# Two weight panels opened together in halves between the blocks of x, in an eight-core decoder layer

## The chip, the cores and the metric

The kernel runs on all eight cores of one Trainium2 chip (cores 0 to 3 on one die, 4 to 7 on the other). Its time is the device time of the slowest core, in microseconds (us). Every core runs the same program: it holds the whole token window in feature-major form and finishes 64 of the 512 tokens. No core waits for another.

## What is computed

One layer of a decoder, in float32: a SwiGLU block added with a factor of one half, a mixer (a Mamba-2 scan branch and an attention branch with top-k keys), a second SwiGLU block, and a final RMSNorm. The change touches the first block only:

```python
def rms_norm(x, g):
    y = x * lax.rsqrt(jnp.mean(x * x, axis=-1, keepdims=True) + EPS)
    return y * g

def swiglu(x, w_gate, w_up, w_down):
    return (silu(x @ w_gate) * (x @ w_up)) @ w_down

x = x + 0.5 * swiglu(rms_norm(x, ffn1_norm), ffn1_w_gate, ffn1_w_up, ffn1_w_down)   # x: 512 x 1024, w_gate, w_up: 1024 x 2816
```

## The kernel before

**Numbers in two halves.** A float32 operand is split into a high half that TensorE can multiply in one pass (type fp32r) and the rest, the low half. ScalarE (ACT) makes the high half by a copy, VectorE (DVE) the low half by a subtraction. A product of a weight block and a block of x is then three matmuls of 128x128 by 128x512: high by high (L1382), high weight by low x (L1383), low weight by high x (L1384).

**x.** It is kept as eight blocks of 128 features by 512 tokens in `xT`. ACT scales block k by its gain into `aH[k]` (L818), DVE forms `aL[k]` (L1127). The factor 1/rms is the same for all features of a token, so it is applied behind the product: DVE multiplies the finished product by `rstd` when it takes it out of its bank (`hidden`, L1008).

**Weight panels.** All weights come in panels of 128 x 1024 floats (512 KB), in the order of a list of steps, through a ring of raw buffers that has four slots at this stage. For panel p, SP starts the DMA into its raw slot (`load(p)`, L580), ACT copies it to `wH` (L737, `split_hi`), DVE subtracts into `wL` (L1002, `split_lo`), and TensorE multiplies its eight blocks with the eight blocks of x, 24 matmuls into one bank (`window`, L1382 to L1384). SP may reload a slot once its low half has been made.

**The steps.** `up1 0`, `up1 1`, `sum 0`, `up1 2`, `up1 3` and so on to `up1 43`; even panels belong to the gate, odd ones to the up projection. The `up1` products take the banks 0, 1, 5 and 6 in turn, so `up1 4` may start when DVE has taken `up1 0` out of bank 0, and `up1 5` when `up1 1` is out of bank 1. Every engine walks through the same list and does its part of each step, in order; each engine waits only for counts of semaphores.

**The start.** SP issues x blocks 0 and 1 as one DMA, panel 0, then x blocks 2 and 3, 4 and 5, 6 and 7, then panels 1, 2 and 3 (L583, L580). ACT takes them in this order: `aH[0]`, `wH` of panel 0, `aH[1]` to `aH[7]`, `wH` of panels 1 and 2, then the eight squares of x (`xsq`, L823), then `wH` of panels 3 and 4, a table load and the square root of the sum (L841). DVE follows: the `aL` blocks and the low halves, then seven additions of squares into `sqacc` (L1135), a wait for all six constants (`const_loaded`), the low halves of panels 3 and 4, the reciprocal `rstd` (L1151), and the products of `up1 0` (`gate_s`) and `up1 1` (`up_s`). GpSimd (POOL) starts the six DMAs of small constants (`convc`, `normc`, `dskc`, `pad`, `dt_bias`, `a_log`; L602, L604) after three memsets. Meanwhile TensorE runs 28 matmuls on a tile of ones (`WARM`, L1422), whose results nobody reads.

**The sum over squares.** `sum 0` is a matmul of ones by `sqacc` (L1434) into a bank of its own. It stands between `up1 1` and `up1 2` on TensorE, and waits for the last addition into `sqacc`. Behind it come, one after the other, the square root on ACT, the reciprocal on DVE, and only then the first product can leave its bank.

## Time and profile before

| | us |
|---|---|
| median of 3 runs | 804.85 (804.4 to 820.77) |
| the profiled execution, its own time | 806.38 |
| span of its slowest core (core 7), first to last instruction | 804.6 |
| outside the span | 1.8 |
| TensorE busy in the span | 791.4 (98%) |
| DVE busy | 476.9 (59%) |
| ACT busy | 393.7 (49%) |
| GpSimd busy | 126.0 (16%) |

The start of a row of the timeline is exact; the length of a TensorE row is modelled, and matmuls overlap, so for TensorE the distance from one start to the next is read, not the length. A row of the waits names who came last. Busy shares are averages over very different stages.

### The profile page before, as it was taken

How to read it: one execution, taken by the hardware profiler on the slowest of the kernel's cores; microseconds unless marked ns; L12 is line 12 of the kernel's file. 1: busy time of each engine (PE TensorE's matmuls, PEld its weight loads, DVE VectorE, ACT ScalarE, POOL GpSimd, SP SyncE). 2: the span in 40 equal slices, each digit the busy share in tenths (PEclk: the TensorE clock that was granted, in tenths of full speed). 3: DMA queues.
4: the chain of work that ended last, by engine and by line, in shares of the span. 5: the costliest groups of instructions: out<-in, count | busy, mean ns of one | idle time of the engine just before them, and what ended most of it. 6: DMA issues, size and time to landing. Idle time of an engine off the chain costs nothing.

```text
span 804.6 us, 9616 instructions; the slowest of 8 cores (798.6 to 804.6 us)
## 1 busy us (share of the span) xinstructions
PE 791.4 (98%) x3616; PEld 621.4 (77%) x3616; DVE 476.9 (59%) x620; ACT 393.7 (49%) x523; POOL 126.0 (16%) x139
## 2 busy tenths in 40 slices
PE   8999999999999999999999999999999999999997
PEld 6688888888888888888886777777788786677774
DVE  2843333333333243333498798898876777769982
ACT  3632223232332232222445465778767586578873
POOL 3122112221222100000240122140030022000000
PEclk8999999999999999999999999999999999999998
DMA  8332332223222322232363357544623789999990
GB/s 213 133 117 93 105 96 89 80 103 104 85 96 72 115 79 96 94 99 88 131 187 127 106 183 226 194 131 152 213 80 131 240 284 313 335 323 343 320 340 26
DMA packets 35806, 127.54 MB, mean 159 GB/s; under 512 B 4192, under 2 KB 4512, under 8 KB 35760
## 3 DMA queue, kind: packets, MB, share of 16 engines
q1 hardware_dynamic: 35424, 126.80, 48.1%
q8 instruction: 29, 0.48, 0.3%
q0 software_dynamic: 192, 0.11, 0.2%
q14 instruction: 17, 0.14, 0.1%
q10 hardware_dynamic: 144, 0.02, 0.0%
HBM read 126.64 MB, written 0.26 MB: 158 GB/s over the span
## 4 chain that ended last, share of the span: by engine, by line
PE 92%; DMA 4%; DVE 1%; ACT 1%; issue 1%; SPq 1%; DVEq 0%; ACTq 0%
PE bank L1382 21%; PE bank L1383 21%; PE bank L1384 21%; PE bank L1413 6%; PE bank L1414 6%; PE bank L1410 5%; DMA raw<-w 4%; PE bank L1504 3%; PE bank L1546 1%; PE bank L1571 1%; PE bank L1578 1%; PE bank L1566 1%; PE bank L1528 1%; PE bank L1523 1%; DVE sqacc L1135 1%
## 5 line engine op out<-in xcount | busy, mean ns | idle before, releaser
L1002 DVE TENSOR_TENSOR wL<-raw,wH 128x1024 fp32r<-128x1024 f32 (+1 forms) x207 | 255.7, 1258 | 190.4 <-ACT wH L737 189.1
L737 ACT ACTIVATE wH<-raw 128x1024 fp32r<-128x1024 f32 (+1 forms) x212 | 214.3, 1039 | 68.3 <-PE bank L1384 57.1
L1382 PE MATMUL bank<-aH,wH 128*128 128x512 f32 (+1 forms) x568 | 226.2, 398 | 3.3 <-DVE aL L1127 3.0
L1383 PE MATMUL bank<-aL,wH 128*128 128x512 f32 (+1 forms) x568 | 222.1, 391 | 0.0
L1384 PE MATMUL bank<-aH,wL 128*128 128x512 f32 (+1 forms) x568 | 222.1, 391 | 0.0
L1382 PEld LDWEIGHTS bank<-aH,wH 128*128 128x128 f32 x568 | 107.7, 190 | 32.2 <-DVE aL L1127 4.7
L1383 PEld LDWEIGHTS bank<-aL,wH 128*128 128x128 f32 x568 | 107.7, 190 | 25.1 <-issue 1.4
L1384 PEld LDWEIGHTS bank<-aH,wL 128*128 128x128 f32 x568 | 107.6, 189 | 24.7
L1382 PE MATMUL bank<-hH,wH 128*128 128x512 f32 x176 | 69.8, 396 | 0.0
L1384 PE MATMUL bank<-hH,wL 128*128 128x512 f32 x176 | 69.8, 396 | 0.0
L1383 PE MATMUL bank<-hL,wH 128*128 128x512 f32 x176 | 69.8, 396 | 0.0
L801 ACT ACTIVATE hH<-hid 128x512 fp32r<-128x512 f32 x22 | 13.9, 632 | 113.0 <-POOL hid L652 113.0
L1413 PE MATMUL bank<-wH,aS 128*128 128x512 f32 x152 | 67.4, 443 | 1.3 <-issue 1.3
L1414 PE MATMUL bank<-wL,aS 128*128 128x512 f32 x152 | 60.4, 398 | 0.0
L652 POOL TENSOR_TENSOR hid<-gate_a,up_s 128x512 f32<-128x512 f32 x22 | 28.4, 1292 | 185.7 <-DVE up_s L1008 160.1
L797 ACT ACTIVATE gate_a<-gate_s 128x512 f32<-128x512 f32 x22 | 13.9, 632 | 56.5 <-DVE gate_s L1008 56.5
L1383 PEld LDWEIGHTS bank<-hL,wH 128*128 128x128 f32 x176 | 33.1, 188 | 8.1
L1384 PEld LDWEIGHTS bank<-hH,wL 128*128 128x128 f32 x176 | 33.1, 188 | 8.1
L1382 PEld LDWEIGHTS bank<-hH,wH 128*128 128x128 f32 x176 | 33.1, 188 | 8.1
L1008 DVE TENSOR_TENSOR up_s<-bank,rstd 128x512 f32<-128x512 f32 x22 | 15.2, 691 | 40.0 <-PE bank L1384 40.0
L1413 PEld LDWEIGHTS bank<-wH,aS 128*128 128x128 f32 x152 | 28.8, 190 | 12.1 <-issue 6.9
L904 ACT ACTIVATE yc<-xp,convc 128x512 f32<-128x512 f32 x20 | 16.3, 814 | 44.1 <-DVE xp L1008 42.6
(268 smaller groups left out, 938.3 us busy)
## 6 DMA issues: line engine op xcount, KB each, us to landing
raw<-w SPq DMA_DIRECT2D x221, 512.0 KB, 5.7
raw<-w SPq DMA_DIRECT2D x16, 448.0 KB, 3.2
xT<-xT_in SPq DMA_DIRECT2D x4, 512.0 KB, 12.8
raw<-w SPq DMA_DIRECT2D x2, 444.0 KB, 3.3
raw<-w SPq DMA_DIRECT2D x1, 296.0 KB, 2.7
outT<-xsk SPq DMA_DIRECT2D x2, 128.0 KB, 1.8
convc<-convc POOLq DMA_DIRECT2D x1, 60.0 KB, 8.1
gains<-gains ACTq DMA_DIRECT2D x1, 16.0 KB, 6.0
```

Of the source, the lines that this page charges most:

```text
L652: gp.tensor_tensor(hid[:], gate_a[:], up_s[:], ALU.mult).then_inc(hid_done, 1)
L737: A(wH[SPLIT_OF[p]][:, 0:WIDTH[p]], raw[SLOT_OF[p]][:, 0:WIDTH[p]], ACT.Copy).then_inc(hi_done, 1)
L904: A(yc[n % 3][:], xp[n % 2][:, 3:], ACT.Identity, bias=convc[:, blk, 4:5], scale=convc[:, blk, 3:4])\
L1002: V.tensor_tensor(wL[SPLIT_OF[p]][:, 0:WIDTH[p]], raw[SLOT_OF[p]][:, 0:WIDTH[p]], wH[SPLIT_OF[p]][:, 0:WIDTH[p]].bitcast(F32), ALU.subtrac ...
L1008: return V.tensor_tensor(dst, out_of(step)[:, 0:cols.stop - cols.start], rstd[:, cols], ALU.mult)
L1382: mm(out, h, rh(b), start=first and b == 0, stop=False)
L1383: mm(out, h, rl_(b), start=False, stop=False)
L1384: ins = mm(out, l, rh(b), start=False, stop=last and b == blocks - 1)
L1410: ins = mm(out, halves[:, 2 * k + b].bitcast(F32), raw[SLOT_OF[p]][:, cols], start=k == 0 and b == 0, stop=k == k_last and b == 1)
L1413: mm(out, halves[:, 2 * k + b], wH[SPLIT_OF[p]][:, cols], start=k == 0 and b == 0, stop=False)
L1414: ins = mm(out, halves[:, 2 * k + b], wL[SPLIT_OF[p]][:, cols], start=False, stop=k == k_last and b == 1)
L1504: ins = mm(out[:, j * w_:(j + 1) * w_], tm[n % TM_RING][:, j * P:(j + 1) * P], fold, start=True, stop=True)
```

## The change

- **Order of loads.** SP now issues x block 0, the first half of panel 0 (four of its eight blocks), x block 1, the first half of panel 1, x blocks 2 and 3, x blocks 4 and 5, the second halves of panels 0 and 1, x blocks 6 and 7, then panels 2, 3 and on. Before, these were five DMAs up to the last x blocks; now they are nine, and panel 1 lies ahead of the last x blocks.
- **Order of products.** TensorE multiplies panels 0 and 1 together: for each pair of x blocks c it does both blocks of panel 0 and then both of panel 1 (`opening`), where before panel 0 was finished ahead of panel 1. ACT and DVE make the high and low halves of these two panels in halves, between the x blocks, with semaphores of their own (`first_loaded`, `first_hi`, `first_lo`).
- **The sum.** The matmul of ones by `sqacc` stands behind `up1 2`, not behind `up1 1`.
- **The constants.** GpSimd starts its six constant DMAs after its other setup and after the last x blocks have landed.
- **Warm-up.** 14 matmuls on ones, not 28.
- **Slot 0 and 1 again.** SP reloads the raw slots of panels 0 and 1 (with panels 4 and 5) once all four half panels have their low halves (`first_lo` at 4); before, panel 4 was loaded as soon as the low half of panel 0 was made.
- **Two added waits on DVE.** Before taking out a convolution product, and before `hid2` in the second SwiGLU, DVE waits for an earlier instruction of its own (`conv_done`, `h2lo_done`).

```diff
--- before.py
+++ after.py
@@ -55,7 +55,8 @@
 FAR = 1.0e30
 SLOT = KD * P
 SPLIT_A, SPLIT_B, SPARE = 4, 1, 2
-WARM = 28
+WARM = 14
+OPEN = 2
 
 RAW_SLOTS = [(4, None, None), (SPARE, ("down1", 3 * KD - 1), "spare"), (1, ("logit", PAIRS - 1), "queries"),
              (5, ("pv", 1), "attention"), (1, ("own", "gs1", 3), "own"), (1, ("att", KD // 2 - 1, 1), "values"),
@@ -217,7 +218,7 @@
     SPLIT_BEFORE.append(_last.get(_slots[0]))
     _last[_slots[0]] = _n
     _slots.rotate(-1)
-HI_COUNT = [sum(not whole(q) for q in range(_n + 1)) for _n in range(N_PANELS)]
+HI_COUNT = [sum(not whole(q) for q in range(OPEN, _n + 1)) for _n in range(N_PANELS)]
 
 
 POOL_LOW = table("""
@@ -225,7 +226,7 @@
 """)
 POOL_AT = {s: [q for q in POOL_LOW if POOL_LOW[q] == s] for s in STEPS}
 POOL_LOWS = {PANEL[s] for s in POOL_LOW}
-DVE_COUNT = [sum(not whole(q) and q not in POOL_LOWS for q in range(_n + 1)) for _n in range(N_PANELS)]
+DVE_COUNT = [sum(not whole(q) and q not in POOL_LOWS for q in range(OPEN, _n + 1)) for _n in range(N_PANELS)]
 POOL_COUNT = [sum(q in POOL_LOWS for q in range(_n + 1)) for _n in range(N_PANELS)]
 
 
@@ -253,7 +254,7 @@
     _last[_slots[0]] = _n
     _slots.rotate(-1)
 FIRST_WINDOW = FREED.index(MIX[-1])
-LAP = [SLOT_OF[:n].count(SLOT_OF[n]) for n in range(N_PANELS)]
+LAP = [SLOT_OF[OPEN:n].count(SLOT_OF[n]) for n in range(N_PANELS)]
 
 
 WIDTH = [SLOT] * N_PANELS
@@ -460,7 +461,9 @@
         raw_ready = [sem(f"raw_ready{i}") for i in range(len(FREED))]
         hi_done, lo_done, pool_lo_done, panel_done, aux_done, tok_done = [sem(n) for n in (
             "hi_done", "lo_done", "pool_lo_done", "panel_done", "aux_done", "tok_done")]
-        x_loaded = [sem(f"x_loaded{i}") for i in range(4)]
+        x_loaded = [sem(f"x_loaded{i}") for i in range(5)]
+        first_loaded = [sem(f"first_loaded{i}") for i in range(OPEN * 2)]
+        first_hi, first_lo = sem("first_hi"), sem("first_lo")
         gains_loaded, const_loaded, const_made = sem("gains_loaded"), sem("const_loaded"), sem("const_made")
         ahi_done, alo_done, sq_done, sqacc_done, x_done = [sem(n) for n in (
             "ahi_done", "alo_done", "sq_done", "sqacc_done", "x_done")]
@@ -507,7 +510,9 @@
                 eng.wait_ge(panel_done, PANEL[step] + panels_of(step))
 
         def wait_lo(eng, p):
-            if p in POOL_LOWS:
+            if p < OPEN:
+                eng.wait_ge(first_lo, OPEN * 2)
+            elif p in POOL_LOWS:
                 eng.wait_ge(pool_lo_done, POOL_COUNT[p])
             else:
                 eng.wait_ge(lo_done, DVE_COUNT[p])
@@ -579,11 +584,16 @@
                     wait_product(sp, FREED[SLOT_OF[p]])
                 sp.dma_start(raw[SLOT_OF[p]][:, 0:WIDTH[p]], w[p, :, 0:WIDTH[p]]).then_inc(raw_ready[SLOT_OF[p]], 16)
 
-            for k in range(4):
-                sp.dma_start(xT[:, 2 * k:2 * k + 2], x[:, 2 * k:2 * k + 2]).then_inc(x_loaded[k], 16)
-                if k == 0:
-                    load(0)
-            for p in range(1, N_PANELS):
+            for c in range(4):
+                half = slice(c // 2 * 4 * P, (c // 2 + 1) * 4 * P)
+                if c:
+                    sp.dma_start(xT[:, 2 * c:2 * c + 2], x[:, 2 * c:2 * c + 2]).then_inc(x_loaded[c + 1], 16)
+                for p in range(OPEN):
+                    if c == 0:
+                        sp.dma_start(xT[:, p], x[:, p]).then_inc(x_loaded[p], 16)
+                    if c % 2 == 0:
+                        sp.dma_start(raw[SLOT_OF[p]][:, half], w[p, :, half]).then_inc(first_loaded[OPEN * (c // 2) + p], 16)
+            for p in range(OPEN, N_PANELS):
                 load(p)
             for c in range(2):
                 sp.wait_ge(out_ready, c + 1)
@@ -598,10 +608,6 @@
             gp.memset(ones[:], 1.0).then_inc(const_made, 1)
             gp.memset(epsc[:], EPS).then_inc(const_made, 1)
             gp.memset(sqacc[:], 0.0).then_inc(sqacc_done, 1)
-            for t, name in ((convc, "convc"), (normc, "normc"), (dskc, "dskc"), (pad, "pad")):
-                pool.dma_start(t[:], const[name]).then_inc(const_loaded, 16)
-            for k, name in enumerate(("dt_bias", "a_log")):
-                pool.dma_start(rowc[:, k], const[name].partition_broadcast(P)).then_inc(const_loaded, 16)
             pool.wait_ge(const_made, 2)
             chain.link(gp.memset(ident[:], 0.0))
             chain.link(gp.affine_select(out=ident[:], in_=ident[:], compare_op=ALU.not_equal, fill=1.0, base=0,
@@ -625,6 +631,12 @@
                     h = (2 * (b // REP) + half) * REP + b % REP
                     chain.link(gp.memset(nslope[half * HD:(half + 1) * HD, b:b + 1], -float(2.0 ** (-8.0 * (h + 1) / 16))))
             gp.memset(small[:], 0.0).then_inc(setup_done, 1)
+
+            pool.wait_ge(x_loaded[4], 16)
+            for t, name in ((convc, "convc"), (normc, "normc"), (dskc, "dskc"), (pad, "pad")):
+                pool.dma_start(t[:], const[name]).then_inc(const_loaded, 16)
+            for k, name in enumerate(("dt_bias", "a_log")):
+                pool.dma_start(rowc[:, k], const[name].partition_broadcast(P)).then_inc(const_loaded, 16)
 
             def group_bcast(t, c, g, n=OWN):
                 return t[:, c, g * HG:(g + 1) * HG].unsqueeze(2).to_broadcast([P, HG, n])
@@ -724,7 +736,7 @@
         @block.scalar
         def _(act):
             A = nc.scalar.activation
-            state = {"split": 0}
+            state = {"split": OPEN}
 
             def split_hi(upto):
 
@@ -812,12 +824,15 @@
             act.wait_ge(const_made, 2)
             warm(ACT.Copy)
             act.wait_ge(gains_loaded, 16)
-            for k in range(KD):
-                if k % 2 == 0:
-                    act.wait_ge(x_loaded[k // 2], 16)
-                A(aH[:, k], xT[:, k], ACT.Copy, scale=gains[:, 0, k:k + 1]).then_inc(ahi_done, 1)
-                if k == 0:
-                    split_hi(1)
+            for c in range(4):
+                half = slice(c // 2 * 4 * P, (c // 2 + 1) * 4 * P)
+                for p in range(OPEN):
+                    k = 2 * c + p
+                    act.wait_ge(x_loaded[p if c == 0 else c + 1], 16)
+                    A(aH[:, k], xT[:, k], ACT.Copy, scale=gains[:, 0, k:k + 1]).then_inc(ahi_done, 1)
+                    if c % 2 == 0:
+                        act.wait_ge(first_loaded[OPEN * (c // 2) + p], 16)
+                        A(wH[SPLIT_OF[p]][:, half], raw[SLOT_OF[p]][:, half], ACT.Copy).then_inc(first_hi, 1)
             split_hi(3)
             for k in range(KD):
                 A(xsq[:, k], xT[:, k], ACT.Square).then_inc(sq_done, 1)
@@ -989,7 +1004,7 @@
             V = nc.vector
             chain = Chain(dve, dve_chain)
             STT = V.scalar_tensor_tensor
-            state = {"split": 0, "rounds": 0}
+            state = {"split": OPEN, "rounds": 0}
 
             def split_lo(upto):
 
@@ -1122,12 +1137,17 @@
                     .then_inc(a_ready, 1)
 
             dve.wait_ge(gains_loaded, 16)
-            for k in range(KD):
-                dve.wait_ge(ahi_done, k + 1)
-                STT(aL[:, k], xT[:, k], gains[:, 0, k:k + 1], aH[:, k].bitcast(F32), ALU.mult, ALU.subtract)\
-                    .then_inc(alo_done, 1)
-                if k == 0:
-                    split_lo(1)
+            for c in range(4):
+                half = slice(c // 2 * 4 * P, (c // 2 + 1) * 4 * P)
+                for p in range(OPEN):
+                    k = 2 * c + p
+                    dve.wait_ge(ahi_done, k + 1)
+                    STT(aL[:, k], xT[:, k], gains[:, 0, k:k + 1], aH[:, k].bitcast(F32), ALU.mult, ALU.subtract)\
+                        .then_inc(alo_done, 1)
+                    if c % 2 == 0:
+                        dve.wait_ge(first_hi, OPEN * (c // 2) + p + 1)
+                        V.tensor_tensor(wL[SPLIT_OF[p]][:, half], raw[SLOT_OF[p]][:, half],
+                                        wH[SPLIT_OF[p]][:, half].bitcast(F32), ALU.subtract).then_inc(first_lo, 1)
             split_lo(3)
             for k in range(1, KD):
                 dve.wait_ge(sq_done, k + 1)
@@ -1233,6 +1253,8 @@
                     if n == 0:
                         dve.wait_ge(edges_made, 1)
                         softplus_end()
+                    if n >= 2:
+                        dve.wait_ge(conv_done, n - 1)
                     evac(step, xp[n % 2][:, 3:]).then_inc(xp_ready, 1)
                     top_rounds(ROUNDS[MIX.index(step)])
                 elif kind == "C":
@@ -1337,6 +1359,8 @@
                     V.reciprocal(rstd2[:], rms2[:]).then_inc(rstd2_ready, 1)
                 elif kind == "uturn":
                     u = step[1]
+                    if u >= 2:
+                        dve.wait_ge(h2lo_done, u - 1)
                     dve.wait_ge(gsil_done, u + 1)
                     src = tiled(out_of(step)[:, 0:4 * OWN])
                     V.tensor_tensor(tiled(hid2[u % 2][:, 0:2 * OWN]), src[:, 2:4], tiled(gsil[u % 2][:]), ALU.mult)\
@@ -1370,14 +1394,11 @@
                     for s, count in left(OWNER[p]):
                         pe.wait_ge(s, count)
 
-            def window(step, rh, rl_, blocks, n=T, first=True, last=True, ready=False):
+            def window(step, rh, rl_, blocks, n=T, first=True, last=True):
 
                 p, out = PANEL[step], out_of(step)[:, 0:n]
                 wait_lo(pe, p)
                 for b in range(blocks):
-                    if ready:
-
-                        pe.wait_ge(alo_done, b + 1)
                     h, l = wH[SPLIT_OF[p]][:, b * P:(b + 1) * P], wL[SPLIT_OF[p]][:, b * P:(b + 1) * P]
                     mm(out, h, rh(b), start=first and b == 0, stop=False)
                     mm(out, h, rl_(b), start=False, stop=False)
@@ -1386,6 +1407,21 @@
 
                         ins.then_inc(window_used, 1)
                 ins.then_inc(panel_done, 1)
+
+            def opening(units):
+
+                for c in range(4):
+                    for p in range(OPEN):
+                        pe.wait_ge(first_lo, OPEN * (c // 2) + p + 1)
+                        for b in (2 * c, 2 * c + 1):
+                            pe.wait_ge(alo_done, b + 1)
+                            h, l = wH[SPLIT_OF[p]][:, b * P:(b + 1) * P], wL[SPLIT_OF[p]][:, b * P:(b + 1) * P]
+                            out = out_of(units[p])[:]
+                            mm(out, h, aH[:, b], start=b == 0, stop=False)
+                            mm(out, h, aL[:, b], start=False, stop=False)
+                            ins = mm(out, l, aH[:, b], start=False, stop=b == KD - 1)
+                        if c == 3:
+                            ins.then_inc(panel_done, 1)
 
             def token_block(tile, kk):
 
@@ -1426,10 +1462,18 @@
                 k = step[1] if len(step) > 1 else 0
                 out = out_of(step)
                 enter(step)
-                if kind == "up1":
-                    window(step, lambda b: aH[:, b], lambda b: aL[:, b], KD, ready=k == 0)
+                if kind == "up1" and k == 0:
+                    opening([("up1", p) for p in range(OPEN)])
+                elif kind == "up1" and k >= OPEN:
+                    window(step, lambda b: aH[:, b], lambda b: aL[:, b], KD)
+                    if k == 2:
+
+                        pe.wait_ge(const_made, 2)
+                        pe.wait_ge(sqacc_done, KD)
+                        mm(out_of(("sum", 0))[:], ones[:], sqacc[:], start=True, stop=True).then_inc(aux_done, 1)
+                elif step == ("sum", 0):
+                    continue
                 elif kind == "sum" and k < 3:
-                    pe.wait_ge(const_made, 2)
                     pe.wait_ge(sqacc_done, KD * (k + 1))
                     mm(out[:], ones[:], sqacc[:], start=True, stop=True).then_inc(aux_done, 1)
                 elif kind == "sum":
```

In the engines' programs this looks as follows. On SP, from its first DMA on (`raw_49` is the raw slot of panels 0 and 4, `raw_50` that of panels 1 and 5, `raw_51` and `raw_52` those of 2 and 3); before:

```order
1 L583 DMA xT<-xT_in 128x1024
2 L580 DMA raw_49<-w 128x1024
3 L583 DMA xT<-xT_in 128x1024 x3
4 L580 DMA raw_50<-w 128x1024
5 L580 DMA raw_51<-w 128x1024
6 L580 DMA raw_52<-w 128x1024
7 L580 DMA raw_49<-w 128x1024
```

and now:

```order
1 L593 DMA xT<-xT_in 128x512
2 L595 DMA raw_49<-w 128x512
3 L593 DMA xT<-xT_in 128x512
4 L595 DMA raw_50<-w 128x512
5 L590 DMA xT<-xT_in 128x1024 x2
6 L595 DMA raw_49<-w 128x512
7 L595 DMA raw_50<-w 128x512
8 L590 DMA xT<-xT_in 128x1024
9 L585 DMA raw_51<-w 128x1024
10 L585 DMA raw_52<-w 128x1024
11 L585 DMA raw_49<-w 128x1024
```

The last x blocks (row 8) have moved behind all of panel 1; panel 2 (row 9) has the same 3 MB ahead of it as before.

On TensorE, around the sum; before, behind the last block of panel 1:

```order
47 L1382 MATMUL bank<-aH,wH_54 128x512
48 L1383 MATMUL bank<-aL,wH_54 128x512
49 L1384 MATMUL bank<-aH,wL_58 128x512
50 L1434 MATMUL bank<-sqacc,ones 128x512
51 L1382 MATMUL bank<-aH,wH_55 128x512
```

and now, behind the last block of panel 2 (`wH_55`, `wL_59`):

```order
71 L1403 MATMUL bank<-aH,wH_55 128x512
72 L1404 MATMUL bank<-aL,wH_55 128x512
73 L1405 MATMUL bank<-aH,wL_59 128x512
74 L1473 MATMUL bank<-sqacc,ones 128x512
75 L1403 MATMUL bank<-aH,wH_56 128x512
```

Panel 2's 24 matmuls now stand ahead of the sum, which they stood behind.

## Rows read from the trace of the kernel before

**Rows 1.** Head and part 1 of the page.
```profile
span 804.6 us, 9616 instructions; the slowest of 8 cores (798.6 to 804.6 us)
PE 791.4 (98%) x3616; PEld 621.4 (77%) x3616; DVE 476.9 (59%) x620; ACT 393.7 (49%) x523; POOL 126.0 (16%) x139
```

**Rows 2.** The cores: span and granted clock.
```profile
core 1: 799.4 us, clock 0.995
...
core 7: 804.6 us, clock 0.990
```

**Rows 3.** Timeline of core 7, ACT (start us, us, engine, line, operation).
```profile
7.86 1.06 ACT L737 ACTIVATE wH<-raw 128x1024 fp32r<-128x1024 f32 x1 [0.34 <-DMA raw<-w]
...
13.31 1.33 ACT L818 ACTIVATE aH<-xT,gains 128x512 fp32r<-128x512 f32 x2 [3.78 <-DMA xT<-xT_in]
16.11 1.33 ACT L818 ACTIVATE aH<-xT,gains 128x512 fp32r<-128x512 f32 x2 [1.47 <-DMA xT<-xT_in]
19.02 1.33 ACT L818 ACTIVATE aH<-xT,gains 128x512 fp32r<-128x512 f32 x2 [1.57 <-DMA xT<-xT_in]
...
21.55 1.06 ACT L737 ACTIVATE wH<-raw 128x1024 fp32r<-128x1024 f32 x1 [0.22 <-DMA raw<-w]
22.52 4.26 ACT L823 ACTIVATE xsq<-xT 128x512 f32<-128x512 f32 x8
26.68 1.99 ACT L737 ACTIVATE wH<-raw 128x1024 fp32r<-128x1024 f32 x2
```

**Rows 4.** Timeline of core 7, TensorE.
```profile
14.87 0.79 PE L1382 MATMUL bank<-aH,wH 128*128 128x512 f32 x1 [2.98 <-DVE aL L1127]
...
22.98 0.40 PE L1383 MATMUL bank<-aL,wH 128*128 128x512 f32 x1
...
28.14 0.39 PE L1384 MATMUL bank<-aH,wL 128*128 128x512 f32 x1
29.40 1.10 PE L1434 MATMUL bank<-sqacc,ones 128*128 128x512 f32 x2 [0.87 <-DVE sqacc L1135]
29.93 0.80 PE L1382 MATMUL bank<-aH,wH 128*128 128x512 f32 x1
30.57 0.40 PE L1383 MATMUL bank<-aL,wH 128*128 128x512 f32 x1
```

**Rows 5.** Timeline of core 7, DVE.
```profile
29.17 2.35 DVE L1002 TENSOR_TENSOR wL<-raw,wH 128x1024 fp32r<-128x1024 f32 x2
31.44 3.35 DVE L1151 RECIPROCAL rstd<-rms 128x512 f32<-128x512 f32 x1
34.82 0.69 DVE L1008 TENSOR_TENSOR gate_s<-bank,rstd 128x512 f32<-128x512 f32 x1
...
39.20 1.54 DVE L1002 TENSOR_TENSOR wL<-raw,wH 128x1024 fp32r<-128x1024 f32 x1 [3.09 <-ACT wH L737]
```

**Rows 6.** Timeline of core 1, ACT, the same stretch.
```profile
16.24 1.06 ACT L737 ACTIVATE wH<-raw 128x1024 fp32r<-128x1024 f32 x1 [0.34 <-DMA raw<-w]
17.47 1.06 ACT L737 ACTIVATE wH<-raw 128x1024 fp32r<-128x1024 f32 x1 [0.17 <-DMA raw<-w]
...
26.45 0.69 ACT L841 ACTIVATE rms<-bank,epsc 128x512 f32<-128x512 f32 x1 [0.55 <-PE bank L1434]
```

**Rows 7.** Windows of core 7 (stretch: us, busy and count of PE, PEld, DVE, ACT, POOL, PEclk, DMA share, GB/s).
```profile
1.00:7.00 6.00, 5.96 (x28) 5.96 (x29) 0.00 (x0) 1.69 (x3) 5.34 (x14) 1.00 0.79 192
7.00:10.00 3.00, 3.00 (x28) 3.00 (x28) 1.80 (x2) 2.19 (x3) 1.91 (x18) 1.00 0.97 204
14.00:20.00 6.00, 5.13 (x12) 3.65 (x12) 3.05 (x5) 2.96 (x6) 0.00 (x0) 0.50 0.91 280
```

**Rows 8.** DMA issues: queue, KB each, median us from issue to landing.
```profile
raw<-w SPq DMA_DIRECT2D x221, 512.0 KB, 5.7
...
rowc<-a_log POOLq DMA_DIRECT2D x1, 16.0 KB, 11.3
```

**Rows 9.** Timeline of core 7, GpSimd: issue of the last constant.
```profile
4.28 0.56 POOL L604 DMA_DIRECT2D rowc<-a_log  x1
```

## The prediction

> **What bounds the kernel now.** I read the head of the page first: TensorE is busy for 98% of a span of 804.6 us [rows 1]. What can be saved is idle time of TensorE, and work of others that stands in its way. The cores do not wait for each other, so I then compared them: core 1 ends at 799.4 and core 7 at 804.6 [rows 2]. The timelines of ACT show where they part. Call S the moment at which ACT starts the high half of panel 2. On core 7 S is 21.55 and on core 1 17.47, 4.1 us earlier [rows 3, 6]. The square root follows 8.98 us after S on core 1 (26.45 - 17.47) and starts 1.13 after the sum's matmul, which is at 29.40 on core 7, so 7.85 after S; 29.40 + 1.13 - 21.55 is 8.98 again [rows 4, 6]. A start that is 4.1 us earlier became a span that is 5.2 us shorter. So whatever the first 30 us save reaches the end, one for one or slightly better; behind the sum TensorE hardly waits.
>
> In these 30 us the chain on core 7 is: the loads arrive one behind the other, x blocks 2 and 3 at 13.31, 4 and 5 at 16.11, 6 and 7 at 19.02, panel 2 at 21.55; then eight squares on ACT with seven additions behind them on DVE; then the sum at 29.40, before which TensorE waited 0.87 [rows 3, 4]. TensorE meanwhile waited for x (2.98 us before 14.87), ran panel 0 piece by piece, and had only its second matmul on panel 1 at 22.98, though panel 1's 24 matmuls need no more than x and their weights. At full clock starts lie (28.14 - 22.98) / 22 = 0.2345 us apart, so a panel is 24 x 0.2345 = 5.63 us [rows 4]. The sum costs 30.57 - 0.23 - 29.40 = 0.94 us of TensorE [rows 4].
>
> **The sum, on core 7.** Before, panel 2 ends at 29.40 + 0.94 + 5.63 = 35.97, which is S + 14.42. After this point both kernels have the same work left. I work out when the new one has done the opening, panel 2 and the sum.
>
> Arrivals. The last x blocks now have 2.5 MB ahead of them, as panel 1 had before. Panel 1 landed before panel 2 by about the 1.23 us that lie between the two on core 1 (17.47 - 16.24), so at 21.55 - 1.23 = 20.3 [rows 3, 6]. The constants no longer share these DMA engines. The trace does not show their price alone, so I bound it. Panel 0 landed by 7.86 and the next x pair at 13.31, 5.45 us for 512 KB, while the two next pairs took 2.80 and 2.91 [rows 3]: at most 5.45 - 2.86 = 2.6 us went to the constants. Panel 4's load, which before was issued at about 10 and now waits for all four halves, also leaves. Nine DMAs in place of five can cost something; the nearest row is a gap of 1.23 between landings, and I take no more than 1 us lost in all. The bounds are 2.6 earlier and 1.0 later. I take 0.8 earlier, the middle of the two: x blocks 6 and 7 land at 19.5.
>
> The opening. From landing to the first matmul on a block it takes ACT and DVE 14.87 - 13.31 = 1.56 us [rows 3, 4]. Then 12 matmuls are left (two blocks of two panels): 19.5 + 1.56 + 12 x 0.2345 = 23.87. The earlier groups of 12 (2.81 us each) fit between the arrivals. The second half of panel 1 lands about where the last x blocks did, 19.0 - 0.8 = 18.2. Its two halves on ACT and DVE are half of 1.06 and of 1.18, about 1.2 with the wait, so the six matmuls on it run from 19.4 to 20.8 and are done before 21.06.
>
> S, panel 2, sum. ACT has two copies of 0.67 behind the last landing: S = 19.5 + 1.33 = 20.83; panel 2 lands at 20.75, in time. Its low half is ready at S + 1.06 + 1.2 = 23.1, before the opening ends. So panel 2 runs from 23.87 to 29.50. The squares are ready at S + 7.85 = 28.7, hidden behind it. The 0.87 us of waiting is gone, and the sum ends at 29.50 + 0.94 = 30.44. The gain is 35.97 - 30.44 = 5.5 us. With the bounds of the arrivals it is 3.7 (1.0 later) and 7.3 (2.6 earlier).
>
> What is late next. Panel 3 needs its low half: DVE makes it behind the additions, from S + 7.62 (29.17 - 21.55) on, 1.18 us, so at 29.6 [rows 5], under 30.44 with 0.8 to spare. `up1 4` needs bank 0, which DVE empties at 34.82 + 0.69 = 35.51, so 6.11 after the sum's start; TensorE needs it at 0.94 + 5.63 = 6.57. Panel 5 is ready at 39.20 + 1.54, 11.34 after the sum's start, and is needed at 12.2 [rows 5]. These slacks of 0.5 and 0.9 us were over 5 us before, since panel 2 stood behind the sum. I cost them at nothing, but they are thin.
>
> The rest. Constants: GpSimd issues six DMAs of 0.56 us behind the last x landing, so the last at 19.5 + 2.8 = 22.3 [rows 9]. DVE waits for all six ahead of panel 3's low half, at 28.5: there are 6.2 us to land. Behind this wait stand the low halves of panels 3 and 4 and the reciprocal, and TensorE waits for all three. It is a real exposure, but the DMA engines have only panels 2 to 5 left then. The reload of slot 0: issued at about 19.5 and landing 5.7 us later at the median [rows 8], 25.2; ACT wants it at S + 6.1 = 26.9. The two added waits on DVE are for its own earlier instructions: nothing. The 14 warm-up matmuls: TensorE does nothing else then; they end by about 7.0, since 28 of the 56 records lie before it [rows 7], and the first product comes at about 9.1: a half panel takes half of 1.06 on ACT and half of 1.18 on DVE from the 7.86 of the trace on. All 28 cost nothing before either, so only the clock counts.
>
> **The clock.** Of 28 matmul records in the six us to 7.0, and again 28 in the three us from 7.0 to 10.0, the rate of the warm-up doubled at about 7.0 [rows 7]. From 14 to 20, behind the wait of 2.98 us, the granted clock was 0.50 (1.2 GHz), with 12 matmuls in 5.13 us, 0.43 each against 0.2345 [rows 4, 7]. In that stretch it cost nothing, as TensorE was ahead of x and the squares. The same behind the last x blocks would now be on the path. The Trainium skill (TensorE: Matmul & The Clock Gate, section HAM oscillation — how this bites in real kernels) says that matmuls in bursts with DMA waits between them can find the lower clock again at each burst, which speaks against this change and against the shorter warm-up. By that rule every one of the opening's 48 matmuls would run at 1.2 GHz; by the row above only those behind a long wait do. I hold with the row: the slow start at 9.1 makes its first 12 matmuls last 5.1 us and so fills the wait for x blocks 2 and 3, and the later waits are under 2 us.
>
> **The rivals.**
> 1. The lower clock falls late in the opening. The low stretch of core 7 held 12 matmuls [rows 7]. Each costs 0.43 - 0.235 = 0.195 more, 2.3 us in all: gain 3.2, time 801.7. For it: 0.50 was granted in this stretch. Against: the waits shrink.
> 2. Given back behind the sum. If panel 4 lands 12 us after its issue, at 31.5, ACT's square root comes at 31.5 + 1.04 + 1.28 = 33.8 in place of 30.6, and the thin slack of bank 0 (0.5) lets 2.7 through: gain 2.8, time 802.1. Against: the median of 5.7.
> 3. It does not do what it says: the x blocks land later than panel 1 did, as all eight cores pull more small pieces. At 2.5 us later than 20.3 the gain is 5.5 - 3.3 = 2.2: 802.7.
> 4. Arrivals much earlier, by 2.6 and the clock high: gain 7.3, time 797.6.
> 5. Slower: the clock stays at 1.2 GHz through the whole opening and into panel 2. From 9.1 on 48 matmuls at 0.43 end at 29.7, panel 2 at full clock at 35.4, the sum at 36.3: already 0.3 later than before. That is the point from which it decides. If panel 2 runs low too, 24 x 0.195 = 4.7 more: 5.0 slower, 809.9. For it: the shorter warm-up and the gap to 9.1. Against: on core 7 the clock came back while TensorE was busy; by 22.98 starts lie 0.2345 apart [rows 4].
> 6. The constants hold DVE: they land more than 11.3 us after their issue, as the last one did before [rows 8]. Issued at 22.3, it lands at 33.6, panel 3's low half at 34.8, against 35.97 before: still 1.2 gained, time 803.7. It needs 12.5 us to cross to slower.
>
> **The numbers.** The profiled execution took 806.38, of which 804.6 is the span of core 7. With 5.5 less that execution would have taken 800.9. The median of the runs shown is 804.85, 1.5 below it, so the forecast is 804.85 - 5.5 = 799.4. The other late cores have the same chain, and core 1 was 5 us ahead, so the slowest core stays one of the late ones. Chances: forecast 0.55 (its own range 797.6 to 801.2); rival 1, 0.15; rival 2, 0.07; rival 3, 0.06; rival 4, 0.07; rival 5, 0.04 and rival 6, 0.03; the rest, 0.03, for what I did not see. The range reaches to rivals 1 to 3, and takes in rival 4's bound with a little for the spread between runs: 796.8 to 803.4. A measurement of this kernel tells about 2% (16 us) from no change; no case above comes near it on either side, so within 2% has 0.98, and 0.01 is left for each side.
>
> **What would show it.** Right: panel 0's and panel 1's matmuls alternate in sixes; the last x blocks' copies start at about 19.5 on the slowest core; the first matmul of panel 2 stands 4.4 us behind that landing; the sum starts with hardly any wait, 5.6 us later; panel 3 follows at about 30.4 without idle time. The arrivals are wrong if x blocks 6 and 7 land later than 20.3. Rival 1 or 5 is right if PEclk is 0.50 in windows past 19 us and starts there lie 0.43 apart. Rivals 2 and 6 show as idle time of TensorE at `up1 3` or `up1 4`, released by DVE. The forecast as a whole is wrong if the sum ends earlier by 5 us but the span does not follow.

## The result, and the profile after

The changed kernel took 800.73 us (median; 800.02 to 864.02), the kernel before 804.39 us in the same session (803.81 to 820.77). The ratio is 0.9955, with a 95% interval of 0.9943 to 0.9967: a gain of 3.7 us (2.7 to 4.6), far within 2%. The forecast was a gain of 5.5. The direction and the range held; of the forecast gain a third is missing. "Undisturbed" below leaves out the executions, most of them on the second chip used, in which some cores were granted a mean TensorE clock of about 0.97 or less and the time was over 808 us.

The head and part 1 of the page, after:

```profile
span 799.5 us, 9600 instructions; the slowest of 8 cores (794.5 to 799.5 us)
PE 785.1 (98%) x3588; PEld 616.6 (77%) x3588; DVE 476.9 (60%) x622; ACT 394.1 (49%) x525; POOL 126.2 (16%) x139
```

TensorE's busy time fell by 6.3 us [rows 1]. Between four and five of them are the warm-up, which filled the windows up to 10.0 before [rows 7] and now ends at 5.9 (8.40 - 2.52, below). The share, 98%, says nothing about the change; the first 32 us do. Slowest and fastest core (span, granted clock), against [rows 2]:

```profile
core 1: 794.5 us, clock 0.997
...
core 6: 799.5 us, clock 0.991
```

Both ends moved by about 5. The profiled execution took 801.2 against 806.38, a gain of 5.2 for this pair; the medians are the better measure of the whole, and the traces of where it comes from.

ACT on core 6, the slowest (start, us, operation, in brackets the idle time ahead and what ended it), against [rows 3]:

```profile
4.73 0.72 ACT L832 ACTIVATE aH<-xT,gains 128x512 fp32r<-128x512 f32 x1 [2.01 <-DMA gains<-gains]
6.99 0.63 ACT L835 ACTIVATE wH<-raw 128x512 fp32r<-128x512 f32 x1 [1.54 <-DMA raw<-w]
10.86 0.72 ACT L832 ACTIVATE aH<-xT,gains 128x512 fp32r<-128x512 f32 x1 [3.24 <-DMA xT<-xT_in]
11.74 0.63 ACT L835 ACTIVATE wH<-raw 128x512 fp32r<-128x512 f32 x1 [0.16 <-DMA raw<-w]
12.97 2.11 ACT L832 ACTIVATE aH<-xT,gains 128x512 fp32r<-128x512 f32 x3 [0.59 <-DMA xT<-xT_in]
...
18.22 1.34 ACT L832 ACTIVATE aH<-xT,gains 128x512 fp32r<-128x512 f32 x2 [0.60 <-DMA xT<-xT_in]
19.48 1.06 ACT L749 ACTIVATE wH<-raw 128x1024 fp32r<-128x1024 f32 x1
20.45 4.26 ACT L838 ACTIVATE xsq<-xT 128x512 f32<-128x512 f32 x8
```

Read the bracketed waits: the last x blocks landed at 18.22, which is 1.3 us earlier than my 19.5, so the end of the loads was better than forecast. The beginning was worse: x block 1, which is a 256 KB load of its own now, came at 10.86, and ACT stood still for 3.24 us for it. S, the start of panel 2's high half, is 19.48.

TensorE on core 6, against [rows 4]:

```profile
8.40 0.51 PE L1420 MATMUL bank<-aH,wH 128*128 128x512 f32 x1 [2.52 <-DVE wL L1149]
8.98 0.40 PE L1422 MATMUL bank<-aH,wL 128*128 128x512 f32 x1
12.42 0.80 PE L1420 MATMUL bank<-aH,wH 128*128 128x512 f32 x1 [3.05 <-DVE aL L1145]
13.01 0.63 PE L1421 MATMUL bank<-aL,wH 128*128 128x512 f32 x1
...
25.23 0.40 PE L1422 MATMUL bank<-aH,wL 128*128 128x512 f32 x1
25.46 0.39 PE L1403 MATMUL bank<-aH,wH 128*128 128x512 f32 x1
...
30.85 0.40 PE L1405 MATMUL bank<-aH,wL 128*128 128x512 f32 x1
31.09 1.02 PE L1473 MATMUL bank<-sqacc,ones 128*128 128x512 f32 x2
31.55 0.79 PE L1403 MATMUL bank<-aH,wH 128*128 128x512 f32 x1
32.18 0.40 PE L1404 MATMUL bank<-aL,wH 128*128 128x512 f32 x1
```

Three products at 8.4 to 9.4, a wait of 3.05, and then no further wait: from 12.42 TensorE works through to the opening's end at 25.46, panel 2 and the sum. The sum at 31.09 follows panel 2's last matmul by 0.24, with no bracket: nothing waits there any more. It costs 32.18 - 0.235 - 31.09 = 0.86 us, and the work behind it starts at about 31.95. Before, this point was 35.97 on core 7 (the end of panel 2, by the prediction's sum), so 4.0 are gained here, and the forecast was 5.5.

Windows of core 6 (columns as in [rows 7]):

```profile
8.00:10.00 2.00, 0.97 (x3) 0.48 (x3) 0.35 (x1) 0.00 (x0) 0.00 (x0) 1.00 1.05 235
10.00:12.00 2.00, 0.00 (x0) 0.00 (x0) 0.39 (x1) 0.98 (x2) 0.00 (x0) 0.73 0.91 299
12.00:14.00 2.00, 1.58 (x4) 1.30 (x5) 1.34 (x3) 1.41 (x3) 0.00 (x0) 0.50 1.03 418
14.00:16.00 2.00, 2.00 (x7) 1.54 (x5) 1.86 (x3) 1.57 (x4) 0.00 (x0) 0.50 1.02 292
16.00:18.00 2.00, 2.00 (x7) 1.58 (x6) 1.72 (x3) 1.33 (x3) 0.00 (x0) 0.56 0.58 230
18.00:20.00 2.00, 2.00 (x10) 1.64 (x9) 1.36 (x3) 1.78 (x3) 1.49 (x3) 1.00 0.88 193
```

In the empty stretch from 10 to 12 the granted clock fell, and it was 0.50 (1.2 GHz) until just before 18. There are four, seven and seven records in two us each at that level, against ten in the last window (a record that crosses the edge of a window is counted on both sides). From 12.42 to 25.46 are 45 matmuls; at full spacing (0.2345) they take 10.55 us, and they took 13.04. The 2.5 us between are the low clock: the 12 matmuls that start from 12.42 to 17.28 take 5.28 us (to 17.70) in place of 2.81.

Core 6 is not alone. Seven of the eight cores, all but core 1, have such a stretch in their opening. On cores 3, 4 and 7 it cost next to nothing: x block 1 had come by 8.2 there, TensorE still waited 0.2 to 0.7 us for x blocks 2 and 3 behind the slow matmuls, and the opening ended at 22.0 to 22.3. Core 5 shows that a single long wait is not needed; behind one of 2.58 us and three products came one of 1.66, and the next matmuls were slow:

```profile
11.05 0.80 PE L1420 MATMUL bank<-aH,wH 128*128 128x512 f32 x1 [1.66 <-DVE aL L1145]
```

DVE on core 6, against [rows 5]:

```profile
22.51 4.68 DVE L1155 TENSOR_TENSOR sqacc<-xsq,sqacc 128x512 f32<-128x512 f32 x6
27.10 2.35 DVE L1017 TENSOR_TENSOR wL<-raw,wH 128x1024 fp32r<-128x1024 f32 x2
32.87 3.35 DVE L1171 RECIPROCAL rstd<-rms 128x512 f32<-128x512 f32 x1 [3.42 <-ACT rms L856]
36.26 0.69 DVE L1023 TENSOR_TENSOR gate_s<-bank,rstd 128x512 f32<-128x512 f32 x1
```

The additions end at about 27.1, four us ahead of the sum. The wait has changed sides: DVE now stands 3.42 us for the root of the sum, while TensorE goes on. `gate_s` empties bank 0 at 36.95, 5.9 us after the sum's start, and TensorE had no idle time there.

### The profile page after: what moved, and what is told of

Read it like the earlier page. It is cut to its first block, busy times and chain, and to the rows that moved or that the text cites. A ratio compares the mean times of both kernels' runs of the same rounds, so it can differ in the third digit from the quotient of the medians.

```text
span 799.5 us, 9600 instructions; the slowest of 8 cores (794.5 to 799.5 us)
## 1 busy us (share of the span) xinstructions
PE 785.1 (98%) x3588; PEld 616.6 (77%) x3588; DVE 476.9 (60%) x622; ACT 394.1 (49%) x525; POOL 126.2 (16%) x139
## 4 chain that ended last, share of the span: by engine, by line
PE 97%; DMA 1%; DVE 0%; ACT 0%; issue 0%; SPq 0%; DVEq 0%; ACTq 0%
PE bank L1403 21%; PE bank L1404 21%; PE bank L1405 21%; PE bank L1449 7%; PE bank L1450 6%; PE bank L1446 6%; PE bank L1548 3%; PE bank L1590 1%; DMA xT<-xT_in 1%; PE bank L1615 1%; PE bank L1622 1%; PE bank L1572 1%; PE bank L1610 1%; PE bank L1567 1%; PE bank L1420 1%; PE bank L1431 1%
## 5 line engine op out<-in xcount | busy, mean ns | idle before, releaser
L1017 DVE TENSOR_TENSOR wL<-raw,wH 128x1024 fp32r<-128x1024 f32 (+2 forms) x205 | 253.2, 1258 | 188.6 <-ACT wH L749 187.3
L749 ACT ACTIVATE wH<-raw 128x1024 fp32r<-128x1024 f32 (+2 forms) x210 | 212.1, 1038 | 66.4 <-PE bank L1405 56.9
L1403 PE MATMUL bank<-aH,wH 128*128 128x512 f32 (+1 forms) x552 | 218.2, 395 | 0.0
L1404 PE MATMUL bank<-aL,wH 128*128 128x512 f32 (+1 forms) x552 | 214.8, 389 | 0.0
L1405 PE MATMUL bank<-aH,wL 128*128 128x512 f32 (+1 forms) x552 | 214.8, 389 | 0.0
L1403 PEld LDWEIGHTS bank<-aH,wH 128*128 128x128 f32 x552 | 104.1, 189 | 26.0 <-issue 3.0
L1404 PEld LDWEIGHTS bank<-aL,wH 128*128 128x128 f32 x552 | 104.1, 189 | 24.5 <-issue 1.4
L1405 PEld LDWEIGHTS bank<-aH,wL 128*128 128x128 f32 x552 | 104.1, 189 | 23.8
```

Source lines behind the costliest of these rows:

```text
L749: A(wH[SPLIT_OF[p]][:, 0:WIDTH[p]], raw[SLOT_OF[p]][:, 0:WIDTH[p]], ACT.Copy).then_inc(hi_done, 1)
L1017: V.tensor_tensor(wL[SPLIT_OF[p]][:, 0:WIDTH[p]], raw[SLOT_OF[p]][:, 0:WIDTH[p]], wH[SPLIT_OF[p]][:, 0:WIDTH[p]].bitcast(F32), ALU.subtrac ...
L1403: mm(out, h, rh(b), start=first and b == 0, stop=False)
L1404: mm(out, h, rl_(b), start=False, stop=False)
L1405: ins = mm(out, l, rh(b), start=False, stop=last and b == blocks - 1)
```

## The experiments

I had two questions: which part of the change gives what, and where the missing 1.6 us of the opening went. The kernel before measured 804.4 to 804.7 (undisturbed) on both chips. For single us I also use the mean over the spans of the eight cores, in undisturbed executions: 800.6 before, 796.7 after (797.1 on the second chip). Single executions of one kernel differ in this mean by about 1 us, so differences of 0.5 from five executions are weak.

**The sum alone.** The kernel before, with only the sum moved behind panel 2.

```diff
+                    if k == 2:
+                        pe.wait_ge(const_made, 2)
+                        pe.wait_ge(sqacc_done, KD)
+                        mm(out_of(("sum", 0))[:], ones[:], sqacc[:], start=True, stop=True).then_inc(aux_done, 1)
+                elif step == ("sum", 0):
+                    continue
```

> The kernel before with one edit: the matmul of ones by sqacc stands behind panel 2, not behind panel 1. Theory (the sum's place alone is worth what the wait ahead of it was): panel 2 starts at 28.4 on a core like core 7, ends at 34.0, the sum at 35.0, against 35.97: 1.0 us faster than before, 803.4. Rival (the two parts of the change are only worth something together, as the sum's chain on ACT and DVE then runs late): no gain, 804.4, with idle time of TensorE at up1 4, released by DVE.

Measured: 803.98, ratio 0.9993 (0.9984 to 1.0002); the mean span is 799.55 against 800.63. So 0.7 to 1.1 us, the wait of 0.87 and no more. TensorE on its core 2:

```profile
34.38 0.39 PE L1384 MATMUL bank<-aH,wL 128*128 128x512 f32 x1
34.61 1.02 PE L1435 MATMUL bank<-sqacc,ones 128*128 128x512 f32 x2
```

The sum stands directly behind panel 2, as in the changed kernel, but panel 2 itself ends only at 34.6, since the old opening ended at 28.99.

**Everything but the sum.** The changed kernel, with the sum back behind panel 1.

```diff
-                    if k == 2:
-                        pe.wait_ge(const_made, 2)
-                        pe.wait_ge(sqacc_done, KD)
-                        mm(out_of(("sum", 0))[:], ones[:], sqacc[:], start=True, stop=True).then_inc(aux_done, 1)
-                elif step == ("sum", 0):
-                    continue
                 elif kind == "sum" and k < 3:
+                    pe.wait_ge(const_made, 2)
```

> The changed kernel with the sum back behind panel 1. Theory: TensorE is through the opening before the squares are ready, so it waits for them until 7.85 us behind S (S is when ACT starts the high half of panel 2), and panel 2 comes behind that: 1.5 to 2.5 us slower than the changed kernel on its late cores, 802.4. Rival (the slack behind the sum is the limit): the sum's chain starts earlier, so the time is the changed kernel's, 800.4.

Measured: 804.98, ratio 1.0007 (0.9999 to 1.0016). Neither figure: the whole gain is gone. TensorE on core 1:

```profile
26.63 2.04 PE L1472 MATMUL bank<-sqacc,ones 128*128 128x512 f32 x2 [4.21 <-DVE sqacc L1155]
27.68 1.42 PE L1403 MATMUL bank<-aH,wH 128*128 128x512 f32 x1
28.90 0.63 PE L1404 MATMUL bank<-aL,wH 128*128 128x512 f32 x1
```

and its windows:

```profile
24.00:26.00 2.00, 0.00 (x0) 0.00 (x0) 1.69 (x4) 1.98 (x4) 0.00 (x0) 1.00 0.42 166
26.00:28.00 2.00, 1.37 (x3) 0.83 (x3) 2.00 (x3) 1.20 (x1) 0.00 (x0) 0.63 0.01 2
28.00:30.00 2.00, 2.00 (x5) 1.24 (x4) 1.32 (x2) 1.27 (x2) 0.00 (x0) 0.52 0.65 213
30.00:32.00 2.00, 2.00 (x10) 1.59 (x10) 2.00 (x1) 0.70 (x1) 0.00 (x0) 1.00 0.59 211
```

The opening ended early, here at 22.4 (26.63 - 4.21), and TensorE then waited for the squares, which come 7.85 us behind S wherever S is (26.63 - 18.79 on this core). On four cores it waited 3.9 to 4.2 us and on the others 1.3 to 2.6. Behind the long waits the granted clock was low: the sum took 2.04 or 1.58 us on those four cores and 1.10 on the others, and panel 2 began slowly. The sum's place and the rest of the change are worth 0.7 and nothing alone, and 3.7 together: the new opening saves time only if something other than the sum stands in the stretch it frees. The rest holds the order of the loads, the order of the products, the constants, the warm-up, the later reload of slots 0 and 1 and the two added waits; only the constants and the warm-up were also run by themselves, so the shares of the others are not shown.

**The warm-up.** 28 matmuls on ones in place of 14 (`WARM = 28`), nothing else.

> The changed kernel with 28 warm-up matmuls in place of 14. Theory (the low clock on the late cores comes from the idle time between the short warm-up and x block 1, and its 13 slow matmuls are on the path): granted clock 1.00 or hardly any stretch at 0.50 behind 12 us, opening done up to 2.5 us earlier on the late cores, 798.5. Rival (x block 1 lands so late on those cores that the clock falls anyway, or what counts is only when the block lands): 800.4, with the stretch at 0.50 still there.

Measured: 800.49, ratio 0.9942 (0.9930 to 0.9954), so the rival's figure and not the theory's; the mean span is 796.18, 0.55 under the changed kernel's, while the slowest core gained nothing clear. Windows of its core 0 and, in a second fence, of its core 1:

```profile
10.00:14.00 4.00, 3.66 (x18) 2.53 (x17) 2.66 (x4) 2.49 (x4) 0.00 (x0) 1.00 0.99 387
```

```profile
14.00:18.00 4.00, 3.90 (x10) 3.14 (x11) 3.15 (x5) 2.27 (x4) 0.00 (x0) 0.57 0.93 294
```

Seven of the eight cores now had no window at 0.50, where seven had one in the trace of the changed kernel; core 1 still had one, and the slowest core sets the time. Its x block 1 had come by 8.07. The wait ahead of its slow matmuls was one of 2.00 us, for x blocks 2 and 3:

```profile
14.10 0.48 PE L1420 MATMUL bank<-aH,wH 128*128 128x512 f32 x1 [2.00 <-DVE aL L1145]
```

So the theory had the clock right and its price wrong. In the traces of all kernels here with the new opening, a stretch at 0.50 stands in the opening of six to eight cores with 14 warm-up matmuls, also where x block 1 comes early, and of one or two cores with 28.

**The constants at the start again.** GpSimd issues its six constants ahead of its setup, as before; the wait for the last x blocks is gone.

```diff
+            for t, name in ((convc, "convc"), (normc, "normc"), (dskc, "dskc"), (pad, "pad")):
+                pool.dma_start(t[:], const[name]).then_inc(const_loaded, 16)
...
-            pool.wait_ge(x_loaded[4], 16)
```

> The changed kernel with the six constant DMAs back at the start of GpSimd's program. Theory (the opening is bound by TensorE's own 45 matmuls behind x block 1, so the last x blocks have some 2.9 us to spare): the last x blocks land 1 to 2.6 us later and the time hardly moves, 800.4 to 801.4, unless x block 1 is delayed too. Rival (the constants stood in the way of the x blocks, and taking them away is the gain): 802.5 to 803.

Measured: 801.82, ratio 0.9961 (0.9947 to 0.9974): 1.1 slower than the changed kernel, and 1.3 by the mean span (798.03), between the two expectations. ACT on its core 7:

```profile
20.41 1.33 ACT L830 ACTIVATE aH<-xT,gains 128x512 fp32r<-128x512 f32 x2 [3.34 <-DMA xT<-xT_in]
```

The last x blocks landed at 19.2 to 20.4 on half of the cores, against 18.4 at the latest in the changed kernel. Six loads that DVE does not need before 25 us cost over 1 us when they run beside the first loads. I had bounded this at up to 2.6 and taken 0.8.

**The changed kernel once more,** unaltered, on the second chip.

> The changed kernel once more, as a standard on the chip of the runs beside it. Every theory expects 800.4 and a ratio of 0.9955.

Measured: ratio 0.9990 (0.9943 to 1.0038); undisturbed 801.14 against 804.66, so 3.5; the mean span is 797.1. The late x block 1 is there too; ACT on its core 2:

```profile
7.43 0.63 ACT L835 ACTIVATE wH<-raw 128x512 fp32r<-128x512 f32 x1 [2.56 <-DMA raw<-w]
10.64 0.72 ACT L832 ACTIVATE aH<-xT,gains 128x512 fp32r<-128x512 f32 x1 [2.59 <-DMA xT<-xT_in]
```

**x blocks 0 and 1 in one load of 512 KB, at the head.**

```diff
-                    if c == 0:
-                        sp.dma_start(xT[:, p], x[:, p]).then_inc(x_loaded[p], 16)
+                    if c == 0 and p == 0:
+                        sp.dma_start(xT[:, 0:2], x[:, 0:2]).then_inc(x_loaded[0], 16)
...
-                    act.wait_ge(x_loaded[p if c == 0 else c + 1], 16)
+                    act.wait_ge(x_loaded[0 if c == 0 else c + 1], 16)
```

> The changed kernel with x blocks 0 and 1 as one DMA of 512 KB, ahead of the first halves of panels 0 and 1, as they were before. Theory (the small pieces at the start are what makes x block 1 late: 8 to 10.9 us, against 6.8 before): x block 1 is there by 7, TensorE has its first 12 matmuls in one piece from about 9.5 on, no wait of 3 us inside them, and the late cores gain 1 to 2 us: 799. Rival (the DMA engines are simply slow in the first microseconds, whatever the pieces): the four pieces are complete at the same time as in the changed kernel, so 800.4.

Measured: ratio 0.9962 (0.9909 to 1.0014); undisturbed 799.86, 1.3 under the changed kernel on the same chip, and 1.0 by the mean span (796.0). ACT copied x block 1 at 7.5 to 9.0.

**That, and 28 warm-up matmuls.**

> The edit of the run before with 28 warm-up matmuls too. If the clock and the late x block 1 are two separate costs, the gains add up: 798.5, opening done at about 22.5 on every core, which is the last x blocks' landing and 4.4 us. If the warm-up alone already holds the clock, there is nothing to add: the time of the run with 28 warm-up matmuls, 800.1.

Measured: ratio 0.9987 (0.9938 to 1.0035), too wide to tell; undisturbed 798.39, from five executions of twelve, hence the repeat below. Windows of its core 6:

```profile
12.00:16.00 4.00, 4.00 (x19) 3.12 (x18) 3.80 (x7) 3.58 (x7) 0.54 (x1) 1.00 1.03 406
16.00:20.00 4.00, 4.00 (x19) 3.21 (x18) 3.57 (x5) 3.93 (x7) 2.85 (x6) 1.00 0.98 255
```

19 records in each 4 us here; on core 6 of the changed kernel 14 matmuls filled the six us from 12 to 18. The mean span is 795.4, 0.6 under the run before. The opening ended at 21.1 to 24.4, not at 22.5 on every core: core 1, the latest, had a stretch at 0.50 behind a wait of 2.15 us for x blocks 2 and 3.

**The old place of the sum, with the wait filled.** Everything but the sum, and 20 matmuls on ones ahead of the sum. Nobody reads what they write.

```diff
+                    if k == 0:
+                        for _ in range(20):
+                            mm(bank[7][:, 0:P], ones[:], ones[:], start=True, stop=True)
                     pe.wait_ge(sqacc_done, KD * (k + 1))
```

> The changed kernel with the sum back behind panel 1, and 20 matmuls on ones (nobody reads them) ahead of the sum, so that TensorE does not idle there. Theory (the order with the sum behind panel 1 lost its 1.8 us because TensorE waited up to 5.7 us for the squares and then ran about nine matmuls at 1.2 GHz): no stretch at 0.50 behind the sum, 2 us faster than without the fill, 802.8. Rival (that order loses its gain elsewhere, behind the sum): no faster than without the fill, 805.

Measured: 805.38, ratio 1.0019 (0.9979 to 1.0059). It does not decide: the fill took 4.46 us and on four cores overran the squares, so that the sum of core 1 stood at 29.4 where they were ready at 27.3. It did keep the granted clock at 1.00.

**x first, in pieces of 256 KB.** x block 1 issued ahead of the halves of the panels, with no other change to the size of a piece.

```diff
-                for p in range(OPEN):
-                    if c == 0:
+                if c == 0:
+                    for p in range(OPEN):
                         sp.dma_start(xT[:, p], x[:, p]).then_inc(x_loaded[p], 16)
+                for p in range(OPEN):
```

> The changed kernel with one swap in SP's order: x block 0, x block 1, then the first halves of panels 0 and 1, all four still DMAs of 256 KB. It tells apart why one DMA for x blocks 0 and 1 gained 1.3 us. If the place in the queue is what counts (x block 1 stood behind half of panel 0), this gains the same: 799.8. If the size of the pieces counts (two DMAs of 256 KB take longer than one of 512 KB), x block 1 and the first half of panel 1 still land at up to 11 us on the late cores: 801.

Measured: 799.95, ratio 0.9941 (0.9929 to 0.9953); undisturbed 799.75, as with one load of 512 KB. So by the slowest core the place in the queue counts, not the size of the piece. By the mean span it gained less (796.7, against 796.0 with one load and 797.1 for the changed kernel on this chip), so a part of the size is not ruled out. ACT on its core 5:

```profile
8.53 0.63 ACT L836 ACTIVATE wH<-raw 128x512 fp32r<-128x512 f32 x1 [3.64 <-DMA raw<-w]
9.07 0.71 ACT L833 ACTIVATE aH<-xT,gains 128x512 fp32r<-128x512 f32 x1
9.68 0.61 ACT L836 ACTIVATE wH<-raw 128x512 fp32r<-128x512 f32 x1
```

ACT could start on the last quarter of the first MB (half of panel 1) at 9.4 to 10.0 on every core, and in the changed kernel at 8.4 to 11.7. So the order changed which quarter comes last, and on the late cores also when. It did not keep the clock up: seven of the eight cores had a stretch at 0.50. The eighth, core 0, kept 1.00 behind an even longer wait than core 6 of the changed kernel:

```profile
9.30 0.50 PE L1421 MATMUL bank<-aH,wH 128*128 128x512 f32 x1 [3.32 <-DVE wL L1150]
```

**The old place of the sum, with a fill of 8.**

> The changed kernel with the sum back behind panel 1 and 8 matmuls on ones ahead of it in place of 20, which overran the squares by 2 to 4 us. 8 take 1.8 us, so they end before the squares are ready on every core and cut the wait from up to 5.7 to up to 3.9 us. Theory (that order loses its gain to the 1.2 GHz behind the wait): residue from the sum's start to the end back from 776 to 774 us on the late cores, 803.3 in all. Rival (the loss is elsewhere): 805.0, as without the fill.

Measured: 804.46, ratio 1.0000 (0.9991 to 1.0009); undisturbed 804.12, the mean span 800.69 against 801.38 without a fill. TensorE on its core 1:

```profile
24.31 1.95 PE L1473 MATMUL bank<-ones 128*128 128x128 f32 x16
27.30 1.12 PE L1475 MATMUL bank<-sqacc,ones 128*128 128x512 f32 x2 [1.04 <-DVE sqacc L1155]
27.86 0.80 PE L1403 MATMUL bank<-aH,wH 128*128 128x512 f32 x1
28.50 0.39 PE L1404 MATMUL bank<-aL,wH 128*128 128x512 f32 x1
```

The clock was 1.00 from 20 us on on every core, and that gave back 0.7 to 0.9 us (by the mean span and the undisturbed median, 804.98 to 804.12). That is between the two expectations. In its old place the sum is tied to S + 7.85, and S came only 0.9 us earlier than before in the mean over the cores (18.8 against 19.7), so 0.9 is all that this order could gain. Even of that nothing shows by the mean span of all undisturbed executions (800.69 against 800.6). But the 19.7 comes from one execution of the kernel before, whose own mean span, 801.3, is 0.6 over that mean. From that trace to this one (800.6) the span fell by 0.6, so most of the 0.9 lies in the choice of the execution; the rest, 0.2 to 0.3, I cannot place.

**The best version once more:** x blocks 0 and 1 in one load, 28 warm-up matmuls.

> The best version so far (x blocks 0 and 1 as one DMA, 28 warm-up matmuls) once more, on another set of runs: 798.4 again if the two edits are worth 1.3 us each on top of the change; over 799.5 if the first reading was luck of five executions.

Measured: 799.25 (798.48 to 800.04), ratio 0.9933 (0.9921 to 0.9945), between the two expectations; the mean span is 795.8. With 798.39 the time before that, it lies 5 to 6 us under the kernel before and 1.5 to 2.8 under the changed one. It is the version I would keep.

## Why the prediction was right or wrong

**Arrivals (forecast: x blocks 6 and 7 at 19.5).** They came at 18.22, inside the bounds. The error was in taking the middle: the constants alone cost 1.1 to 1.3 us, against a total of 0.8 that I took for constants and pieces together.

**The first arrivals.** Here I had no number of my own. I took the first product at 9.1 from panel 0's landing at 7.86; it came at 8.4. But the step after that, x block 1, had no term in my working, and it came at 10.86. It has half of panel 0 ahead of it in the new order, which the listing of SP's queue shows. Two runs that put it ahead gave 1.3 to 1.4 us back at the slowest core, and 1.0 and 0.4 by the mean span.

**The step that failed** is "The earlier groups of 12 (2.81 us each) fit between the arrivals", and with it the opening's end at the last landing plus 1.56 plus 12 matmuls. By that sum, 18.22 gives 18.22 + 1.56 + 2.81 = 22.6; it ended at 25.46. TensorE did not wait for x at all from 12.42 on: it was behind, bound by its own 45 matmuls. At full clock they would have ended at 23.0, and 2.5 us are the low clock. Against the forecast's 23.87 the opening is 1.59 late, and this is the whole error at the sum: 29.50 + 1.59 = 31.09 is where panel 2 ended. It takes both, a late x block 1 and the low clock behind it: core 0, the other core with x block 1 at 10.8, ended its opening at 24.76, while the cores with a low clock and x block 1 by 8.2 ended theirs by 22.3.

**The clock.** I saw that a long wait lowers it, and costed the slow matmuls at nothing, because they would fill the wait for x blocks 2 and 3. The slow start came 3.3 us later than I had put it, and there was no wait left to fill. That matmuls behind waits of under 2 us run at full clock does not hold either (core 5, 1.66 us). Rival 1 had the price (2.3 for 2.5) but for the end of the opening, while the slow matmuls stood at its start and still counted; its 801.7 is nearer to 800.73 than the forecast's 799.4. The rule of the Trainium skill (TensorE: Matmul & The Clock Gate, section HAM oscillation — how this bites in real kernels), that bursts with DMA waits between them can find the lower clock again, was nearer than my reading for the first wait. Carried on to all 48 matmuls, as I had done, it went too far: the trace has full clock from 18 on, and the kernel with x blocks 0 and 1 in one load and 28 warm-up matmuls has 19 records in 4 us from 12 on. On the warm-up it pointed the right way: 14 more matmuls left one core in place of seven with a low stretch. That was worth 0.55 us by the mean span, which is hardly clear of the spread, and once x block 1 was early 0.6 to 1.5 us (799.86 to 799.25 or 798.39) at the slowest core and 0.2 to 0.6 by the mean span.

**The sum.** Right: no wait ahead of it, the squares ready four us before (27.1 against S + 7.85 = 27.3), a cost of 0.86 for 0.94. That it is worth so little alone and so much with the new opening follows from the same chain, and the two kernels that do one part each show it.

**Behind the sum.** Right to cost at nothing: bank 0 was free 5.9 us after the sum's start, needed at 6.57. Rivals 2 and 6 did not come. The last constant, issued by 22.1 on every core, landed in time:

```profile
rowc<-a_log POOLq DMA_DIRECT2D x1, 16.0 KB, 5.7
```

5.7 us in place of 11.3 [rows 8], and DVE waited at most 0.64 us for it, while TensorE did not.

**Carried to the end.** 4.0 us were gained at the sum of the slowest core, 5.1 at its end in this pair of traces, and 3.7 in the medians, as the profiled execution before was 2.0 over its median. The slowest core of one trace is too rough for one for one. In the mean over the eight cores, the end of panel 2 and the sum moved from 34.1 (the sum's end, 28.51, and 5.63) to 29.6, and the span from 801.3 to 796.6: 4.6 at both. So it is one for one, as the comparison of cores 1 and 7 had said. Rival 3 fell, as the last loads came before 20.3. Rival 4 had their time nearly (2.1 earlier, for 2.6), but not the high clock that it asked for. Rival 5 fell: the low clock ended at 18, far ahead of panel 2.

**What stays open.** Why x block 1, behind half a panel, comes at 10.8 on two cores, at 9.4 to 9.5 on two more and by 8.2 on the other four, and which core it hits; what besides the wait just ahead decides whether the clock falls; what the order of loads and the order of products are worth each; and 0.2 to 0.3 us in the kernel with the old place of the sum and a fill of 8.

## What to carry to other kernels

When an order of loads is cut finer, write down the arrival of every piece and not only of the last one, for around the first waits the matmul engine can lose its clock, and once it is the bound its slow matmuls no longer hide. Moving a late result off the engine's path and shortening the work ahead of it may each be worth little or nothing and still be worth several us together; test both apart and together before throwing one away. Keep loads that are needed late out of the first arrivals, and the warm-up long enough to reach the first real product.

## What the runs showed that I had not expected

- The length of the last wait did not tell whether the granted clock fell. On core 6 it was 0.50 for 12 matmuls behind a wait of 3.05 us, and on core 5 behind one of 1.66; with x first, core 0 kept 1.00 behind one of 3.32. Each slow matmul took 0.43.
- The clock followed what stood in the gap and not whether its results are used. With the sum in its old place, four cores fell to 0.50 behind waits of 3.9 to 4.2 us ahead of the sum; 8 matmuls on ones (16 records, 1.95 us), in gaps that were 4.3 and 4.4 us long on two cores, kept it at 1.00 on all.
- The first MB of loads took until 7.6 to 11.7 us on the eight cores, over all orders tried; the kernel before, too, spread by 1.8 us there.
